# A hybrid decoder layer on eight cores: the first norm's shift moved into bias columns, squares taken singly, and GpSimd adding squares in the last pass

## What was changed

The shift of the first norm leaves `HT`. `HT` now holds the scaled x alone, and the shift's product with each projection block is formed once, as a column (`BCOL`; a row block `BIASV` for the window values), from two bf16 parts of the shift, and added where the projection is taken out of PSUM. In the start the first group is projected before the four shift chunks, whose loads stand behind six projection blocks; the evacuations are held until the columns are there. The squares of x are issued one by one into eight tiles of their own, ahead of their sums. The 16 chunks of the stages go 4, 8 and 4 over three stages instead of 8 and 8 over two. In the last pass GpSimd adds the eight squares of each of the first three groups, and one product with ones is left. The search for a placement of the tiles is changed too.

```diff
-                S.op("act", ... out=SQ[s], in_=XT[:, k, :], func=AF.Square ...)
-                mm(bank, None, None, ONESB, SQ[s], k == 0, k == 7, [bONES, bSQ[s]])
+        def x_square(k):
+            S.op("act", lambda h: h.activation(out=SQX[k], in_=XT[:, k, :], func=AF.Square), ...)
+        def x_sum(k, bank):
+            mm(bank, None, None, ONESB, SQX[k], k == 0, k == 7, [bONES, bSQX[k]])
         def x_scale(k):
-            S.op("dve", lambda h: h.scalar_tensor_tensor(out=XT[:, k, :], in0=XT[:, k, :], scalar=GC1[:, k:k + 1],
+            S.op("dve", lambda h: h.scalar_tensor_tensor(out=HT[:, k, :], in0=XT[:, k, :], scalar=GC1[:, k:k + 1],
-        def x_shift(k):
-            S.op("dve", lambda h: h.tensor_scalar(out=HT[:, k, :], in0=XT[:, k, :], scalar1=MODCOL[:, k:k + 1],
...
+            def plus(eng, out, in_, m, r, w):   # act: Identity with bias=BCOL[:, m:m+1]; dve: tensor_scalar add
             def swv_after(t):
-                    copy_on("act", swv_tile_out(t), bk(b, None, (0, 128))...)
+                    S.op("dve", lambda h: h.tensor_tensor(out=swv_tile_out(t), in0=bk(b, None, (0, 128))...,
+                        in1=BIASV..., op=ALU.add), ...)
...
+        def pool_sum(acc, bacc, sqs, bsqs, i, n):
+            if i == 0:
+                return
+            first = (sqs[0], [bsqs[0]]) if i == 1 else (acc, [bacc])
+            out = (sqs[1], [bsqs[1]]) if i == n - 1 else (acc, [bacc])
+            S.op("pool", lambda h: h.tensor_tensor(out=out[0], in0=first[0], in1=sqs[1], op=ALU.add), ...)
...
-                        S.op("act", ... out=QRAW[:, m - 2, :], in_=bk(b), func=AF.Copy, scale=GQKV[:, m - 2:m - 1] ...)
+                        S.op("act", ... out=QRAW[:, m - 2, :], in_=bk(b), func=AF.Identity,
+                                                           scale=GQKV[:, m - 2:m - 1], bias=BCOL[:, 10 + m:11 + m] ...)
-                    S.op("act", lambda h: h.activation(out=SQ[s], in_=bk(b), func=AF.Square), ...)
+                    S.op("act", lambda h: h.activation(out=SQ[s], in_=bk(b), func=AF.Square, bias=BCOL[:, m:m + 1]), ...)
...
-        for i, n2 in enumerate(first):
-            ada_dma(n2, (i + 2) % 8)
+        for i in range(4):
+            ada_dma(first[i], (i + 2) % 8)
         for blk in (0, 1, 2, 3, 4):
             win_dma(blk)
         S.dma("pool", ... WINR ...)
-        for blk in (5, 6, 7):
-            win_dma(blk)
+        for i in range(4, 8):
+            ada_dma(first[i], (i + 2) % 8)
+        win_dma(5)
...
+        held = hold[0] = []
+        for part in lats + [kr]:
+            for _, f, _ in part:
+                f()
+        hold[0] = None
+        for i in range(4, 8):
+            for f in ada_items(first[i], (i + 2) % 8, i % 2):
+                f()
+        def bias_cols(blks, bank):
+            for m in blks:
+                for k in range(8):
+                    mm(bank, None, (2 * m, 2 * m + 2), WIN[m][:, k, :], SHC[:, k, :], k == 0, k == 7, [bWIN[m], bSHC])
+            # BTMP: copied from the bank; BCOL: sum of the two parts, both on dve
+        bias_cols([0, 1, 2, 3, 4], 0)
+        bias_cols([10], 1)
+        for f in held[:5]:
+            f()
+        run_items(kvstat)
+        held[5]()
...
+            if G == 0:
+                groups = [qp[2], qp[3], bq, swq_[0], swq_[1]]
+                groups += spread([swq_[2], swq_[3], bv, swv_[0], qp[4]], [[x] for x in square_items])
+                groups += [x_sum_stream(rotB), flat(swv_[1:])] + spread(qp[5:], scales) + [swap, xnext]
             else:
-                    groups += [[x] for x in shift_items] + [xnext]
+                    groups += spread([[]] * 3, scales) + [xnext]
...
+                    body = spread(body[3:], [[x] for x in square_items])
+                    later = lats[:3] + body + kp + vp + qp[:5] + [x_sum_stream(rotB)] + qp[5:]
...
-            for k in range(8):
+            for k in ((7,) if tree else range(8)):
                 s = sq2[(G, k)]
-                mm(b, None, None, ONESB, SQ2[s], k == 0, k == 7, [bONES, bSQ2[s]])
+                mm(b, None, None, ONESB, SQ2[s], tree or k == 0, k == 7, [bONES, bSQ2[s]])
-                    square_of(G, fb)
+                    square_of(G, fb, tree=G < NG - 1)
```

More of the change, by code:

```diff
@@ L225, in place @@
     rnd = np.random.RandomState(1)
-    for attempt in range(4000):
-        keys = [(a.phases == PH_ALL, (a.hi - a.lo) * (1.0 + 0.5 * rnd.rand())) for a in asked]
+    for attempt in range(6000):
+        amp = 0.5 + 2.0 * (attempt % 4)
+        keys = [(a.phases == PH_ALL, (a.hi - a.lo) * (len(a.phases) if attempt % 3 == 2 else 1) * (1.0 + amp * rnd.rand())) for a in asked]
+        cut = rnd.randint(2, len(PH_ALL))
         done, plan = [], {}
@@ L230, in place @@
             a = asked[i]
-            lo, size = 0, a.hi - a.lo
-            for l, h in sorted((l, h) for l, h, ph in done if ph & set(a.phases)):
-                if l - lo >= size:
-                    break
-                lo = max(lo, h)
-            if lo + size > nbytes:
-                break
+            size = a.hi - a.lo
+            busy = sorted((l, h) for l, h, ph in done if ph & set(a.phases))
+            if attempt % 2 and PH_ALL.index(a.phases[0]) >= cut:
+                lo = nbytes - size
+                for l, h in sorted(busy, key=lambda b: -b[1]):
+                    if h <= lo:
+                        break
+                    lo = min(lo, l - size)
+                if lo < 0:
+                    break
+            else:
+                lo = 0
+                for l, h in busy:
+                    if l - lo >= size:
+                        break
+                    lo = max(lo, h)
+                if lo + size > nbytes:
+                    break
             done.append((lo, lo + size, set(a.phases)))
@@ L331, in build_program @@
             bSQ2.append(b)
+        ACC2, bACC2 = tile1("ACC2", [128, 512], F32, "e")
         RX2, bRX2 = tile1("RX2", [128, 512], F32, "ce")
@@ L429, in build_program @@
         CSX, bCSX = tile1("CSX", [128, 512], F32, "sa012x")
[L430 to L434, removed]
-        KPE, bKPE = tile1("KPE", [128, 512], BF16, "a012x")
+        TK = [LATF[:, i, :] for i in range(2)]
+        bTK = bLF
+        KPE, bKPE = tile1("KPE", [128, 512], BF16, "a012x")
+        SQX, bSQX = [], []
+        for i in range(8):
+            v, b = tile1(f"SQX{i}", [128, 512], BF16, "sa01")
+            SQX.append(v)
+            bSQX.append(b)
+        BIASV, bBIASV = tile1("BIASV", [128, 128], F32, "sa012x3")
+        SHB, bSHB = tile1("SHB", [128, 2, 8, 128], BF16, "sa0")
         RX, bRX = tile1("RX", [128, 512], F32, "sa012")
@@ L546, in next @@
                 return b
+        hold = [None]
         def group(rot, rows, cols, pairs, after):
@@ L557, in go @@
                     if i == n - 1:
-                        after(st["b"])
+                        if hold[0] is None:
+                            after(st["b"])
+                        else:
+                            hold[0].append(lambda: after(st["b"]))
                 items.append(go)
@@ L569, in swa_streams @@
         def swa_streams(G, rot):
+            def plus(eng, out, in_, m, r, w):
+                if eng == "act":
+                    S.op("act", lambda h: h.activation(out=out, in_=in_, func=AF.Identity, bias=BCOL[:, m:m + 1]), r=r + [bBCOL], w=w)
+                else:
+                    S.op("dve", lambda h: h.tensor_scalar(out=out, in0=in_, scalar1=BCOL[:, m:m + 1], scalar2=None, op0=ALU.add),
+                         r=r + [bBCOL], w=w)
             def swk_after(b):
-                copy_on("act" if G == 0 else "dve", SWK[:, G * 512:(G + 1) * 512], bk(b), [bankb[b]], [bSWK[G]])
+                plus("act" if G == 0 else "dve", SWK[:, G * 512:(G + 1) * 512], bk(b), 5, [bankb[b]], [bSWK[G]])
             def swq_after(c4):
                 def f(b):
-                    copy_on("act" if c4 % 2 == 0 or G == 0 else "dve", SWQ[:, :, c4, :],
-                            bk(b).rearrange("p (a b) -> p a b", a=4, b=128), [bankb[b]], [bSWQ[c4]])
+                    plus("act" if c4 % 2 == 0 or G == 0 else "dve", SWQ[:, :, c4, :],
+                         bk(b).rearrange("p (a b) -> p a b", a=4, b=128), 6 + c4, [bankb[b]], [bSWQ[c4]])
                 return f
@@ L580, in f @@
                 def f(b):
-                    copy_on("act", swv_tile_out(t), bk(b, None, (0, 128)).rearrange("p (a b) -> p a b", a=2, b=64),
-                            [bankb[b]], [bSWV[t]])
+                    S.op("dve", lambda h: h.tensor_tensor(
+                        out=swv_tile_out(t), in0=bk(b, None, (0, 128)).rearrange("p (a b) -> p a b", a=2, b=64),
+                        in1=BIASV.rearrange("p (a b) -> p a b", a=2, b=64), op=ALU.add), r=[bankb[b], bBIASV], w=[bSWV[t]])
                 return f
@@ L603, in ada_stream, with x_sum_stream @@
             return [(2.5, lambda: half(0), None), (2.5, lambda: half(1), None)]
-        def x_stat_stream(rot):
```

(126 more changed lines are left out.)

40 lines of the change are left out of this document (19 added, 21 removed).

## The computation

```python
mod = silu(c) @ w_ada + b_ada                 # (B, 6*1024)
sh1, sc1, g1, sh2, sc2, g2 = split(mod, 6)
h = rmsnorm(x, norm_mix_g) * (1 + sc1) + sh1  # x: (8, 2048, 1024)
proj = h @ w_in                               # 1440 columns: q 384, kv 256, rope 32, swa q 512, k 128, v 128
y = concat(mla(q, kv, rope), swa(sq, sk, sv)) # causal latent attention; window of 128 with sinks
x = x + g1 * (y @ w_o)
h = rmsnorm(x, norm_mlp_g) * (1 + sc2) + sh2
x = x + g2 * (square(relu(h @ w_up)) @ w_down)
out = rmsnorm(x, final_g)
```

## Baseline

| | |
|---|---|
| time, median of 3 | 977.66 us (977.59 to 978.02) |
| profiled execution | 978.23 us, span of its slowest core 976.7 us |
| busy over the span | TensorE 867.4, ScalarE 517.0, VectorE 349.7, GpSimd 86.0 us |
| TensorE, 600 to 900 us | 300.00 us busy, 1392 matmuls |
| TensorE, 80 to 100 us | 11.71 us busy, granted clock 0.75 |
| GpSimd, one product of 128x512 (L874) | 1292 ns |

### One profiled run, no edit

The page is one execution under the profiler, slowest core; times in us unless marked ns, Lnnn a source line. Parts: engine busy times, 40 slices in busy tenths (PEclk is TensorE's granted clock), DMA queues, the critical chain, the costliest instruction groups (busy, mean ns, idle before and its releaser), DMA issues.

```text
span 976.7 us, 12706 instructions; the slowest of 8 cores (973.0 to 976.7 us)
## 1 busy us (share of the span) xinstructions
PE 867.4 (89%) x4366; PEld 388.3 (40%) x4366; DVE 349.7 (36%) x549; ACT 517.0 (53%) x779; POOL 86.0 (9%) x107
## 2 busy tenths in 40 slices
PE   2486777987999899999898999999999999999995
PEld 1233323432444344443333444444444444444442
DVE  0452648425731641225652222111222221111456
ACT  2155464676778778886667333444333334445542
POOL 5000101211111110123000000000000000000000
PEclk9998879997999999999999999999999999999998
DMA  8993514342100034206809004040042200000224
GB/s 182 167 174 104 141 22 80 84 87 44 33 1 1 1 68 106 87 1 199 146 2 167 4 1 73 14 87 1 1 87 35 53 1 0 1 1 1 88 86 173
DMA packets 13167, 63.49 MB, mean 65 GB/s; under 512 B 1712, under 2 KB 1968, under 8 KB 9392
## 3 DMA queue, kind: packets, MB, share of 16 engines
q0 software_dynamic: 8352, 36.41, 22.6%
q1 hardware_dynamic: 4752, 26.27, 7.8%
HBM read 90.69 MB, written 8.39 MB: 101 GB/s over the span
## 4 chain that ended last, share of the span: by engine, by line
PE 75%; DVE 8%; ACT 8%; issue 5%; DMA 4%; POOL 0%; DVEq 0%; ACTq 0%; POOLq 0%
PE ps L472 65%; PE ps L882 5%; PE ps L835 5%; DMA arena<-win 4%; ACT arena L866 3%; DVE arena L1156 2%; DVE arena L1113 1%; ACT arena L1116 1%; ACT arena L476 1%; DVE arena L530 1%; DVE arena L918 1%; ACT arena L478 1%; DVE arena L484 1%; DVE arena L916 1%; ACT arena L898 1%
## 5 line engine op out<-in xcount | busy, mean ns | idle before, releaser
L472 PE MATMUL ps<-arena 128*128 128x512 bf16 (+3 forms) x3630 | 775.7, 357 | 90.6 <-DMA arena<-wada 32.5
L472 PEld LDWEIGHTS ps<-arena 128*128 128x128 bf16 (+1 forms) x3630 | 324.6, 99 | 495.2 <-issue 171.0
L1147 DVE SCALAR_TENSOR_TENSOR arena<-ps,arena 128x512 f32<-128x512 f32 x128 | 95.2, 750 | 313.6 <-PE ps L472 313.6
L866 ACT ACTIVATE arena<-ps 128x1024 bf16<-128x1024 f32 x158 | 158.9, 1022 | 85.0 <-PE ps L472 39.3
L1134 ACT ACTIVATE arena<-ps 128x512 f32<-128x512 f32 x128 | 76.3, 596 | 213.4 <-PE ps L472 213.4
L835 PE MATMUL ps<-arena 128*128 128x512 bf16 (+1 forms) x320 | 86.5, 352 | 6.6 <-ACT arena L866 4.8
L882 PE MATMUL ps<-arena 128*128 128x512 bf16 (+1 forms) x320 | 87.8, 358 | 2.1 <-DVE arena L498 2.1
L1135 ACT ACTIVATE arena<-arena 128x512 bf16<-128x512 f32 x128 | 80.7, 631 | 11.8
L1016 ACT ACTIVATE arena<-arena 128x512 bf16<-128x512 f32 x56 | 35.3, 631 | 51.5 <-DVE arena L1147 38.9
L874 POOL TENSOR_TENSOR arena<-arena 128x512 bf16<-128x512 f32 x32 | 41.3, 1292 | 217.7 <-ACT arena L873 142.7
L894 DVE COPY arena<-ps 64x512 f32<-64x512 f32 x32 | 22.0, 688 | 74.9 <-PE ps L882 43.2
(11 more groups left out here) (46 smaller groups left out, 278.1 us busy)
## 6 DMA issues: line engine op xcount, KB each, us to landing
arena<-wada POOLq DMA_DIRECT2D x24, 512.0 KB, 8.2
arena<-xt SPq DMA_DIRECT2D x8, 1024.0 KB, 9.5
arena<-xt SPq DMA_DIRECT2D x4, 2048.0 KB, 10.5
arena<-wup POOLq DMA_DIRECT2D x8, 1024.0 KB, 12.7
arena<-wdn POOLq DMA_DIRECT2D x8, 1024.0 KB, 19.1
out<-arena SPq DMA_DIRECT2D x16, 512.0 KB, 2.6
arena<-win POOLq DMA_DIRECT2D x11, 256.0 KB, 40.9
arena<-wo POOLq DMA_DIRECT2D x1, 2048.0 KB, 21.7
```

The costliest lines, as they stand in the source:

```text
L472: S.op("pe", lambda h: h.matmul(bk(bank, rows, cols), lhsT=lhsT, rhs=rhs, start=start, stop=stop), r=r, w=[bankb[bank]])
L866: S.op("act", lambda h: h.activation(out=PT[p][:, :, c0:c1], in_=PS[:, b0:b0 + 2, c0:c1], func=AF.Exp, scale=sc), r=[bankb[b0], bankb[b0 + ...
L1147: S.op("dve", lambda h, b=b, fb=fb: h.scalar_tensor_tensor(out=X1T[G][:, fb, :], in0=bk(b), scalar=MODCOL[:, 40 + fb:41 + fb], in1=X1T[G][ ...
```

## Timing with the edit

Change in run time: +0.49%.

The changed kernel takes 982.09 us as a median of 20 runs, the kernel before 978.16 us in the same jobs: ratio 1.0049, 95% interval 1.0035 to 1.0062. It is slower by about 4 us; the forecast was 969 us, with a range of 959 to 979.

A forecast was written before the change was run, and what follows sets the result against it. The prediction had TensorE setting the pace from 600 us, and before that the start waiting for weights and the first head groups for TensorE's inputs. Its terms, -2 -3 -4, took 977.7 to about 969 us, range 959 to 979.

The forecast's parts named there:

- The start's own delay: Start: last shift chunk near 50 us, then its products, bias columns and ten evacuations; first attention unit 6 us later.
- the delay would be absorbed: First stage, 80 to 100 us: much of the 6 us later start absorbed, as the second x group lands near 80 us.
- The gain in the stages: Attention stages: 5 us off the first for scaling without shift; net 3 us off stages 1 and 2 for squares' waits.
- The tail's 4 us: Last pass: 21 sums leave TensorE's stream at 0.216 us each, 4.5 us; GpSimd's add nearly keeps up, so 4 us.
- The rival near 981 us: Start and stages: evacuations and bias columns unabsorbed, square waits become scaling waits; +6 to +8 against -4; slower overall 0.13.
- -2 for the start and the first stage: Start and stage 0: 5 us saved on eight tiles' scaling without shift, net of the late start 2 us off.
- -3 for the next two: Stages 1 and 2: 5 of 8.5 us of square waits go, scaling costs 1 us a stage; net 3 us off.

## Review

### Why the prediction was wrong

The main cause: the change makes the first attention stage start late, by two serial pieces of work in front of it, and that delay runs through to the end. One is the order of the start. The shift's weight chunks land behind six projection blocks, the bias columns wait for them, and ten evacuations on ScalarE wait for the columns. The other is 16 broadcasts of the shift, 5.67 us in a row on VectorE, ahead of two evacuations that TensorE needs. With the chunks loaded first again and each bias column formed right before its projection, the kernel took 976.84 us (0.9992 of the kernel before); with only the broadcasts moved behind those evacuations 976.05 us (0.9982); with both 971.84 us (0.9939), against 982.09 us as changed (1.0049) and 978.16 us before. So the two cost 10.3 us, and what is left of the change gains about 6 us.

- **The start's own delay was sized rightly.** The prediction put the first attention unit 6 us later, behind a last chunk near 50 us, the bias columns and ten evacuations in a row. As a mean of the eight cores the unit came at 70.5 instead of 64.8 us. On the slowest core the last chunk landed at about 49 us, and ScalarE's ten evacuations ran from 54.1 to 60.2 us.
- **That the delay would be absorbed was wrong, and is the step that failed first.** The prediction took the second group of x, which lands near 80 us, for the limit of the stage, because TensorE was busy for only 11.7 of 20 us from 80 to 100 us. With the old order of the start put back alone, the first unit came 3.5 us earlier as a mean of the eight cores, the later heads of attention 2 to 3.4 us, and the end 5.2 us. No engine waited for that load: in the changed kernel it landed about 12.6 us after its issue at 66.8 us, and its first tile was squared at 93.2 us. TensorE's idle time in the kernel before was not one wait for one load either: it lay between pieces issued in order, in waits of 0.9, 2.0 and 5.3 us, the longest for a query evacuation on VectorE, and such waits move with the start.
- **The broadcasts were left out of the sum.** They stand in the change as 16 short VectorE instructions of 254 ns and were not counted. Their place was what mattered. They stood in front of two evacuations while the stage's pieces have two PSUM banks, and TensorE waited 7.6 us there, 2.0 us once they were moved. They cost 6.0 us of the end; that term was missing. The Trainium skill, VectorE: DVE Perf Modes, section on the TRN2 errata, says that instructions with SBUF sources pay a fixed cost each and advises tiles of at least 512 elements. The trace agrees in kind: 16 broadcasts of 128 elements took 5.67 us, 354 ns each with the gaps, while one scaling of 512 elements, another operation and in fp32, took 747 ns.
- **The gain in the stages was right as a sum, and by luck in its parts.** The prediction took 8 us: 5 in the first stage for scaling without a shift, and 3 net in the second and third, for squares issued ahead of their sums, less 1 us a stage for the scaling. With both delays taken out, the first unit was 2.1 us late and the last head 7.3 us early as means of the eight cores: 9.4 us gained in between. But 9.3 of them came in the first stage and 0.1 in all that follow. TensorE's waits for squares did go, from 8.5 to 0.8 us; 4.4 of the 8.5 us lay in the first stage, where the prediction did not look for them. Pairing the squares with their sums again cost 10 us, and those waits went from 0.8 to 9.1 us.
- **The tail's 4 us did not come.** Giving the sums of three groups back to TensorE left the time as it was, 981.85 against 982.09 us. Around each group's last norm the pace is set by an evacuation, the square, two ScalarE steps and eight VectorE scalings. Seven products fewer, 1.51 us, shortened that by 0.30 us, and TensorE waited for the rest. That TensorE was busy for 14.1 of the 15 us from 940 to 955 us in the kernel before did not mean that it set the pace there. Once, after a wait of 2.11 us, its granted clock fell to 0.67, which cost 1.7 us, more than three times 0.3 us. GpSimd kept up, as forecast: TensorE never waited for its sums.
- **The rival near 981 us came close by luck.** The prediction's strongest way to end slower had the late start unabsorbed and the waits for squares turned into waits for the scaling, +6 to +8, against -4 from the tail. The first half came. But the waits for scaled x only went from 1.3 to 2.8 us, the tail gave no 4 us, and the broadcasts, 6.0 us, were not in it.

In numbers: the forecast was -2 for the start and the first stage, -3 for the next two and -4 for the tail. The runs give about +10 for the two delays and -6 for all that is left of the change; the tail's part in that is none that the times can show, and about 0.7 us lost by the traces.

Left open: of the delay in the start, how much belongs to the chunk order and how much to the evacuations held in a row; the two were undone together. About 2 us of the 5 us between the timed medians with and without the late start are not found at the heads of the attention stages. And of what the rest of the change gains, no run shows how much belongs to the scaling without a shift, to the chunks spread over three stages, to the new order of pieces or to the new placement of the tiles.

### What to carry to other kernels

Here work put ahead of the first unit of an in-order stage was paid nearly in full. Count it so unless one single wait behind it, named in the trace, can be shown to end at the same time as before; a load that lands late is such a wait only if an engine is seen to wait for it. Count the small set-up instructions of a change too, and look at what stands behind them on their engine: 5.67 us of broadcasts cost 6 us more in front of two evacuations than where VectorE was idle, and there they held TensorE for 1.1 us at most. Before taking instructions off an engine for being busy, find the chain that ends its next wait; what was removed beside that chain here turned into waiting, 0.30 us gained of 1.51 us.

### What the runs showed of the hardware

In the last pass of the changed kernel a wait of 2.11 us was followed by matmuls of 512 columns at the lower clock, with granted clocks of 0.67 and 0.77 in the next two stretches of 3 us. The waits of 1.54 and 1.53 us in the same pass left it at 1.00, and so did those of 0.90 us in the kernel with the sums on TensorE. The fall is not certain: all five kernels with GpSimd's sums have the wait of 2.11 us on all eight cores, and in 39 of these 40 cases the clock fell. In the one where it did not, the stretch to the next restart took 16.30 us instead of 17.99.

Of the price of a matmul, the Trainium skill, TensorE: Matmul & The Clock Gate, in its section "Wait — 56ns, not 53.3ns?", gives 215.7 ns from start to start for 512 columns at 2.4 GHz. The trace agrees: 1392 matmuls in 300 us, 215.5 ns each.

GpSimd's sum of two tiles of 128x512 took 1156 ns, the product before it 1292 ns.
